# A split-precision feed-forward whose first product is taken in seven block products instead of eight

## The diff under test

The first feed-forward matrix is no longer taken 16 pairs of output tiles at 96 matmuls each. Two pairs stay plain; the other fourteen take the pair of output tiles x even and odd contraction tiles x two token halves as a 2x2 block product in seven block products of 4 tiles x 3 matmuls (84 matmuls). For these VectorE makes four sums of blocks of the activations once (16 tiles of 128x512), and for each pair GpSimd makes four sums of weight blocks. ScalarE now rounds the weights (128x512 pieces, a ring of four), and GpSimd subtracts for the low part. After six of the seven block products VectorE adds a bank of PSUM into a block; ScalarE copies the first. The finished hidden blocks go to DRAM, one megabyte per pair. Then the second matrix is taken over all 4096 hidden features in 32 plain products; the hidden rows come back from DRAM and are split by ScalarE and VectorE a few products ahead. The residual hT is written to DRAM before the norm scales it in place, and read back before the second matrix.

```diff
+        HID = FF // (2 * P)
+        KP = 4
+        PROD = (1, 6, 2, 7, 5, 4, 3)
+        BANK = {1: 0, 2: 0, 6: 1, 7: 1, 4: 1, 5: 2, 3: 2}
+        OPENS = (1, 6, 5)
+        PLAIN = 2
+        SEQ = [(g, i) for g in range(PLAIN, HID) for i in range(7)]
...
+        fraw = [sb(f"fraw{x}", [P, 2 * KP, 2 * P], F32, R + 28 + 8 * x) for x in range(2)]
+        NS = 4
+        fw_h, fw_l = sb("fw_h", [P, NS, KP, P], F32R, R + 44), sb("fw_l", [P, NS, KP, P], F32R, R + 52)
+        wsum = sb("wsum", [P, KP, P], F32, K0 + 1)
+        blocks = [sb(f"blocks{x}", [P, 4, 512], F32, R + 60 + 8 * x) for x in range(2)]
...
+        def w_source(w):
+            if w >= NP:
+                n, half = divmod(w - NP, 2)
+                return draw[n % 2][:, KP * half:KP * half + KP]
+            if w < W0:
+                n, half = PIECE[w]
+                return fraw[n // 2][:, KP * half:KP * half + KP, n % 2 * P:(n % 2 + 1) * P]
+            g, i = SEQ[w - W0]
+            return {1: wt(g, 0, 0), 6: wt(g, 0, 0), 2: wt(g, 0, 1), 7: wt(g, 1, 0), 5: wsum[:], 4: wt(g, 1, 1),
+                    3: wt(g, 0, 1)}[PROD[i]]
...
+        def operand(t, b):
+            x, i = place(t, b)
+            return op_h[x][:, i], op_l[x][:, i]
+        def raw_f(t, b):
+            return (hT[:, t] if t < 8 else stage[t % 4])[:, 512 * b:512 * b + 512]
...
+        def store_f(sp, g):
+            if g < PLAIN:
+                sp.wait_ge(f_plain, 2 * g + 2)
+            else:
+                sp.wait_ge(f_done, 3 * (g - PLAIN + 1))
+            sp.dma_start(f_scr[g].rearrange("b p t -> p b t"), blocks[g % 2][:]).then_inc(f_out[g % 2], 16)
 
         def sp_phase7(sp):
-            load_range(sp, N_FFN + 2, N_FOX + 2)
+            for g in range(2):
+                load_w(sp, g)
+            for j in range(8):
+                sp.wait_ge(ps_free, N_OUT1 + j + 1)
+                sp.dma_start(x_scr[:, j], hT[:, j]).then_inc(spill, 16)
+            for g in range(2, HID):
+                sp.wait_ge(fw_lo, 4 * (g - 1) if g - 2 < PLAIN else W0 + at[g - 2, 6] + 1)
+                load_w(sp, g)
+                store_f(sp, g - 2)
+                if g == 10:
+                    sp.wait_ge(o_lo, NX)
+                    for x in range(2):
+                        sp.wait_ge(f_out[x], 32)
+                    sp.dma_start(hT.rearrange("p j (b t) -> p (j b) t", b=2),
+                                 f_scr[0:4].rearrange("g b p t -> p (g b) t")).then_inc(f_first, 16)
...
+            for n in range(2, NDT):
+                sp.wait_ge(fw_lo, NP + 2 * (n - 2) + 2)
+                load_dense(sp, n)
+                for t in after.get(n, ()):
+                    sp.wait_ge(o_lo, NX + 2 * (t - 4) + 2)
+                    load_f(sp, t)
...
+            def low_w(w):
+                pool.wait_ge(fw_hi, w + 1)
+                pool.tensor_tensor(fw_l[:, w % NS], w_source(w), fw_h[:, w % NS].bitcast(F32), ALU.subtract
+                                   ).then_inc(fw_lo, 1)
+            for w in range(W0):
+                low_w(w)
+            for n, (g, i) in enumerate(SEQ, W0):
+                p = PROD[i]
+                if p == 1:
+                    pool.wait_ge(fw_in[g % 2], 16 * (g // 2 + 1))
+                    pool.drain()
+                    pool.tensor_tensor(wsum[:], wt(g, 1, 0), wt(g, 1, 1), ALU.add).then_inc(fw_sum, 1)
+                    pool.drain()
+                    pool.tensor_tensor(wt(g, 1, 0), wt(g, 0, 0), wt(g, 1, 0), ALU.subtract).then_inc(fw_sum, 1)
+                elif p == 6:
+                    pool.drain()
+                    pool.tensor_tensor(wt(g, 0, 0), wsum[:], wt(g, 0, 0), ALU.subtract
+                                       ).then_inc(fw_sum, 1)
+                elif p == 3:
+                    pool.drain()
+                    pool.tensor_tensor(wt(g, 0, 1), wt(g, 0, 1), wt(g, 0, 0), ALU.subtract).then_inc(fw_sum, 1)
+                low_w(n)
+            for w in range(NP, NP + 2 * NDT):
+                low_w(w)
+            split(pool, N_FOX, N_FOX + 2)
...
+            for k in range(KT):
+                if k % KP == 0:
+                    pe.wait_ge(fw_lo, k // 2 + 2)
+                for b in range(2 if k == 0 else 1):
+                    pe.wait_ge(o_lo, b + 1 if k == 0 else k + 2)
+                    for n in range(2):
+                        for c in ((b,) if k == 0 else (0, 1)):
+                            mm = plain_products(pe, n, k, c, k == 0, k == KT - 1)
...
+            for n, (g, i) in enumerate(SEQ, W0):
+                p = PROD[i]
+                if g - 2 < PLAIN:
+                    if p == 1:
+                        pe.wait_ge(f_relu, g)
+                    elif p == 2:
+                        pe.wait_ge(f_act, g - PLAIN + 1)
+                    elif p in (7, 4, 3):
+                        pe.wait_ge(f_dve, dve_reads[g, {7: 1, 4: 3, 3: 4}[p]])
+                elif p == 1:
+                    pe.wait_ge(f_dve, dve_reads[g - 2, 2])
+                elif p == 2:
+                    pe.wait_ge(f_act, g - PLAIN + 1)
+                elif p == 6:
+                    pe.wait_ge(f_dve, dve_reads[g - 2, 5])
+                elif p == 5:
+                    pe.wait_ge(f_dve, dve_reads[g - 2, 6])
+                elif p in (7, 4, 3):
+                    pe.wait_ge(f_dve, dve_reads[g, {7: 1, 4: 3, 3: 4}[p]])
+                pe.wait_ge(fw_lo, n + 1)
+                dst = PS[:, 3 * (g % 2) + BANK[p]]
+                for j in range(KP):
+                    if g == PLAIN and p in SUMS:
+                        pe.wait_ge(o_lo, KT + 1 + KP * SUMS.index(p) + j + 1)
+                    wh, wl = fw_h[:, n % NS, j], fw_l[:, n % NS, j]
+                    xh_, xl_ = op_h[j][:, i], op_l[j][:, i]
+                    for m, (w, x) in enumerate(((wh, xh_), (wh, xl_), (wl, xh_))):
+                        mm = pe.matmul(dst, w, x, start=(p in OPENS and j == 0 and m == 0), stop=(j == KP - 1 and m == 2),
+                                       skip_group_check=True)
+                mm.then_inc(f_mm, 1)
...
+            for n in range(NDT):
+                if n == 1:
+                    pe.wait_ge(f_dve, len(dve_reads))
+                elif n >= 2:
+                    pe.wait_ge(f_dve, len(dve_reads) + n - 1)
+                for k in range(KT):
+                    if k % KP == 0:
+                        pe.wait_ge(fw_lo, NP + 2 * n + k // KP + 1)
+                    t = n // 8 * 8 + k
+                    w = (NP + 2 * n + k // KP) % NS
+                    for b in range(2):
+                        if n % 8 == 0:
+                            pe.wait_ge(o_lo, NX + 2 * t + b + 1)
+                        hi, lo = operand(t, b)
+                        wh, wl = fw_h[:, w, k % KP], fw_l[:, w, k % KP]
+                        for m, (w_, x_) in enumerate(((wh, hi), (wh, lo), (wl, hi))):
+                            mm = pe.matmul(dense_bank(n)[:, 512 * b:512 * b + 512], w_, x_, start=(k == 0 and m == 0),
...
+            def high_w(w):
+                if w >= NS:
+                    act.wait_ge(f_mm, w - NS + 1)
+                if w >= NP:
+                    n = (w - NP) // 2
+                    act.wait_ge(fw_in[n % 2], 8 * HID + 16 * (n // 2 + 1))
+                elif w < W0:
+                    act.wait_ge(fw_in[PIECE[w][0] // 2], 16)
+                else:
+                    g, i = SEQ[w - W0]
+                    act.wait_ge(fw_in[g % 2], 16 * (g // 2 + 1))
+                    if PROD[i] in (6, 7, 5, 3):
+                        act.wait_ge(fw_sum, sums_made[g, PROD[i]])
+                act.activation(fw_h[:, w % NS], w_source(w), ACT.Copy).then_inc(fw_hi, 1)
...
+            def plain_out(n):
+                dst = blocks[n // 2][:, n % 2 * 2:n % 2 * 2 + 2]
+                act.wait_ge(f_mm, plain_piece(n, 1) + 1)
+                act.activation(dst, PS[:, 2 * n:2 * n + 2], ACT.Relu).then_inc(f_relu, 1)
+                act.drain()
+                act.activation(dst, dst, ACT.Square).then_inc(f_plain, 1)
+            for w in range(NS):
+                high_w(w)
+            for k in range(KT):
+                high_rows(k)
...
+            plain_out(0)
+            plain_out(1)
+            high_sums(6)
+            high_w(W0)
+            high_sums(5)
+            plain_out(2)
+            high_w(W0 + 1)
+            high_sums(7)
+            high_sums(4)
+            plain_out(3)
+            high_w(W0 + 2)
...
+                high_w(n + NS - 1)
+                if PROD[i] == 1:
+                    act.wait_ge(f_mm, n + 1)
+                    act.wait_ge(f_out[g % 2], 16 * (g // 2))
+                    act.activation(blocks[g % 2][:, C21], PS[:, 3 * (g % 2)], ACT.Copy).then_inc(f_act, 1)
+                if g == HID - 1:
+                    for t, b in beside_last(i):
+                        high_f(t, b)
...
+            dve.wait_ge(spill, 144)
+            dve.wait_ge(ms_done, 3)
...
+            def sums_x(p):
+                if p == 7:
```

(240 more changed lines are left out.)

105 lines of the change are left out of this document (69 added, 36 removed).

## The computation

```python
h = h + concatenate([attn, gdn]) @ w_out
hn = _rmsnorm(h, norm_ffn_w)
h = h + square(relu(hn @ w_ffn_in)) @ w_ffn_out   # 1024 -> 4096 -> 1024
return _rmsnorm(h, norm_final_w)
```

## The kernel as it stood

| what | before |
|---|---|
| median time (3 runs) | 2536.74 us (2536.14 to 2537.23) |
| profiled execution, its span | 2537.82 us, 2536.0 us |
| TensorE busy, matmuls | 2437.3 us, 13182 |
| VectorE, ScalarE, GpSimd busy | 997.9, 723.1, 691.3 us |
| mean granted TensorE clock | 0.976 |
| one output-tile add of the residual (VectorE, 128x1024 from PSUM) | 1221 ns |

### Profiler output for the unedited kernel

How to read it: one execution, slowest core, us unless ns; L and a number is a source line. 1 busy time by engine, 2 the same in 40 slices (tenths; PEclk the granted TensorE clock), 3 DMA queues, 4 the chain that set the end, 5 groups by cost and what they waited for, 6 DMA issues and landing times.

```text
span 2536.0 us, 33223 instructions
## 1 busy us (share of the span) xinstructions
PE 2437.3 (96%) x13182; PEld 2073.2 (82%) x13182; DVE 997.9 (39%) x1479; ACT 723.1 (29%) x1147; POOL 691.3 (27%) x431
## 2 busy tenths in 40 slices
PE   7999997899899999999999999999999999999997
PEld 5788876899777888888888878988888788888886
DVE  4276625455525312212203343123333343567533
ACT  4144545122412200101001121134543113655121
POOL 2222202344222333333323323221111231121321
PEclk9999998899899999999999989999999999999998
DMA  6722212322331111111111115533431345523422
GB/s 211 211 59 67 68 51 64 90 57 75 116 108 33 50 50 50 50 47 44 50 50 50 50 33 208 151 83 91 118 109 68 118 167 132 142 65 143 150 91 91
DMA packets 257967, 232.11 MB, mean 92 GB/s; under 512 B 43233, under 2 KB 228359, under 8 KB 256312
## 3 DMA queue, kind: packets, MB, share of 16 engines
q1 hardware_dynamic: 234680, 170.65, 23.8%
q10 hardware_dynamic: 23168, 59.81, 6.5%
HBM read 167.41 MB, written 65.11 MB: 92 GB/s over the span
## 4 chain that ended last, share of the span: by engine, by line
PE 91%; DVE 3%; DMA 2%; ACT 1%; issue 1%; POOL 0%; POOLq 0%; DVEq 0%; SPq 0%; ACTq 0%; PEldq 0%; PEld 0%
PE PS L286 40%; PE PS L305 18%; PE PS L1852 4%; PE PS L2509 3%; PE PS L1807 3%; PE PS L2065 2%; PE PS L424 2%; PE PS L1346 2%; PE PS L1340 2%; PE PS L718 1%; PE PS L2054 1%; PE PS L2348 1%; PE PS L696 1%; PE PS L1357 1%; PE PS L706 1%
## 5 line engine op out<-in xcount | busy, mean ns | idle before, releaser
L253 POOL CAST Wh<-Wraw 128x1024 fp32r<-128x1024 f32 x141 | 147.5, 1046 | 1379.9 <-PE PS L286 612.6
L255 POOL TENSOR_TENSOR Wl<-Wraw,Wh 128x1024 fp32r<-128x1024 f32 x141 | 367.5, 2607 | 20.3
L1726 ACT ACTIVATE rbuf<-PS 128x1024 f32<-128x1024 f32 x32 | 32.9, 1028 | 491.1 <-PE PS L286 480.7
L286 PE MATMUL PS<-Fh,Wl 128*128 128x512 f32 x512 | 157.6, 389 | 0.0
L286 PE MATMUL PS<-Fl,Wh 128*128 128x512 f32 x512 | 157.6, 389 | 0.0
L286 PE MATMUL PS<-Fh,Wh 128*128 128x512 f32 x512 | 157.6, 389 | 0.0
L286 PE MATMUL PS<-XAh,Wh 128*128 128x512 f32 x440 | 139.7, 399 | 2.6 <-DVE hT L1661 2.2
L305 PE MATMUL PS<-XAh,Wh 128*128 128x512 f32 x328 | 134.8, 411 | 2.1 <-POOL Wl L255 2.1
L286 PE MATMUL PS<-XAl,Wh 128*128 128x512 f32 x440 | 136.3, 391 | 0.0
L286 PE MATMUL PS<-XAh,Wl 128*128 128x512 f32 x440 | 135.9, 390 | 0.0
L286 PE MATMUL PS<-XBh,Wl 128*128 128x512 f32 x440 | 135.5, 389 | 0.0
(11 more groups left out here) (433 smaller groups left out, 5417.0 us busy)
## 6 DMA issues: line engine op xcount, KB each, us to landing
Wraw<-in_w_in SPq DMA_DIRECT2D x66, 512.0 KB, 4.3
Wraw<-in_w_ffn_in SPq DMA_DIRECT2D x32, 512.0 KB, 4.0
Wraw<-in_w_ffn_out SPq DMA_DIRECT2D x32, 512.0 KB, 4.0
x_scr<-hT SPq DMA_DIRECT2D x2, 4096.0 KB, 14.8
Wraw<-in_w_out SPq DMA_DIRECT2D x16, 512.0 KB, 4.1
gate_scr<-gbuf ACTq DMA_DIRECT2D x16, 512.0 KB, 2.6
gin<-gate_scr ACTq DMA_DIRECT2D x8, 1024.0 KB, 7.0
xtok<-in_x SPq DMA_DIRECT2D x4, 1024.0 KB, 8.2
```

The lines of the kernel that those rows point to most:

```text
L253: pool.tensor_copy(Wh[:, slot], Wraw[:, slot])
L255: pool.tensor_tensor(Wl[:, slot], Wraw[:, slot], Wh[:, slot].bitcast(F32), ALU.subtract).then_inc(w_ready, 1)
L286: mm = pe.matmul(PS[:, 2 * bank + b, :], w[:, slot, k], x[:, b * 512:(b + 1) * 512], start=(c == 0 and m == 0), stop=(c == len(xs) - 1 and ...
```

## Forecast, written ahead of the run

The prediction took TensorE to bound the feed-forward and summed -38.1 for the matmuls, +4 at the start and +3 at the passage to -31, or 2506 us, range 2496 to 2532.

## Timing with the edit

The edit saved 1.2% of the run time.

The changed kernel took 2508.32 us (median of 3 runs, 2505.17 to 2509.33) against 2536.74 us: ratio 0.988, 95% interval 0.9866 to 0.9893, or 28.4 us less. The profiled execution took 2509.33 us, its span is 2507.6 us, 28.4 us under the span before. TensorE's busy time fell from 2437.3 to 2405.6 us, its matmuls from 13182 to 13014, which is 168 less.

What follows compares the result with a forecast made beforehand.

Steps and rivals of the forecast that it cites:

- 168 x 0.227 = 38.1 us: Feed-forward on TensorE: fourteen pairs fall from 96 to 84 matmuls, 0.227 us each, all of the saving on the path.
- 18.4 us: GpSimd's total time in a pair, just under TensorE's 19.1 us, so TensorE stays the bound with small stalls.
- 13.3 for eleven operations: GpSimd in a pair: four sums and seven low parts of 128x512, priced by half of 2412 ns, 13.3 us.
- 1.6 for two turns with ScalarE: GpSimd in a pair: twice it waits for ScalarE to round a sum, about 0.63 us plus signals, together 1.6 us.
- 1 for gaps: GpSimd in a pair: the gaps between its operations may be 1 us.
- 2.5 for delays by VectorE: GpSimd in a pair: four VectorE operations reading two SBUF operands, half of 1225 ns each, add 2.5 us.
- The strongest way to the other side: Block-product pairs: VectorE's PSUM adds delay GpSimd, gaps are larger; 22 us a pair, 41 us back, near 2547; slower 0.12.
- The 4 us at the start: Start of the feed-forward: GpSimd subtracts weights beside VectorE's norm and splitting, which loses 4 us.
- The write of the residual to DRAM: Before the feed-forward: issued at 784.25 with until 790.78 us, which should do; no cost was put in the sum.
- The 3 us at the passage: Passage into the second matrix and its splits from DRAM: may cost 3 us.
- The main term: Feed-forward on TensorE: 168 of 3072 matmuls removed, -38.1 us.
- 31: Whole kernel: the forecast net gain in us, -38.1 + 4 + 3 = -31, giving 2506 us.

## Afterwards

### Why the prediction was right

**The main cause: 168 matmuls fewer on the engine that bounds the feed-forward.** The prediction took 168 x 0.227 = 38.1 us off, all on the path. In the changed kernel the 1176 matmuls of the block products ran in 266.3 us without one wait, at 0.2266 us each. With the twelve matmuls of each pair put back into a bank nobody reads, and nothing else altered, that stage took 38.2 us longer and the kernel 2542.81 us, 1.0016 of the time before, against 0.988 for the change. The order of the two matrices, the trip through DRAM and the moved splitting bring nothing by themselves: with the old count of matmuls they leave the kernel 4 us slower than before.

**GpSimd keeps up, as forecast, though three terms were off.** The prediction summed GpSimd's work in a pair to 18.4 us, of the 19.1 that TensorE takes: 13.3 for eleven operations, 1.6 for two turns with ScalarE, 1 for gaps and 2.5 for delays by VectorE. The trace shows 17.1. An undisturbed operation takes about 1.285 us, so eleven take 14.1; the turns are 1.65 us, the gaps 0.6. The delays are only 0.7 us, in two of the eleven: the third sum (1538 ns against 1290) and the last of the three low parts behind it (1737 ns). The 2.5 us let each of four VectorE operations hold GpSimd for its whole length; but in the kernel before, the median of GpSimd's subtraction, 2412 ns, was close to its least, 2361, and only its worst, 3378, was 1 us longer. One GpSimd addition more in each pair left the time at 2508.13 us; three made it 2541.12 us, and TensorE then waited for the weights. So the margin lies between one and three operations of 1 us.

**The strongest way to the other side did not come, for a reason the trace shows.** That way, a pair of 22 us and a time of 2547, needed VectorE's adds from PSUM to hold GpSimd up. They took 687 ns, each with one input in SBUF and one in PSUM, and a GpSimd sum that began at 967.31 us beside such an add (967.09 to 967.78) took its usual 1.29 us. Three of the four squarings of a pair, with both inputs in SBUF, took 1004 ns in the mean against 0.69 us undisturbed. The Trainium skill, "SBUF — State Buffer", section "SBUF: two separate sides", says that VectorE with two SBUF inputs and a GpSimd operation that reads SBUF exclude each other for a whole instruction, whichever starts first. The trace agrees on both sides: a squaring that began at 970.58 beside a GpSimd operation of 970.00 to 971.30 took 1.26 us, and the GpSimd operation that began at 971.46, before the squaring's end at 971.84, took 1.54 us. Each was lengthened by 0.13 to 0.15 us less than the time for which the two overlap (0.57 of 0.72 us, 0.25 of 0.38).

```profile
970.00 1.30 POOL L1847 TENSOR_TENSOR fw_l<-fraw,fw_h 128x512 fp32r<-128x512 f32 x1
...
970.58 1.26 DVE L2150 SCALAR_TENSOR_TENSOR blocks<-blocks 128x512 f32<-128x512 f32 x1
...
973.31 0.69 DVE L2150 SCALAR_TENSOR_TENSOR blocks<-blocks 128x512 f32<-128x512 f32 x1
```

**The 4 us at the start were too many: 1.9.** The prediction gave 4 us to the start of the feed-forward, where it expected GpSimd's subtractions to slow VectorE's norm and split, tile by tile. GpSimd made four of them at 787.75 to 793.4, mostly while TensorE spread the norm over the partitions, and then none until 808; VectorE's tiles followed each other at about 2.33 us, where it had been 2.50 before. The write of the residual to DRAM, issued at 783.79 us, was in time, as the prediction took it to be. What was lost is 0.7 us (the first matmul came 12.89 us after the last residual add began, against 12.18; VectorE's first scaling now stands behind both halves of the spread row, at 792.09 us, where it had started at 790.78 behind the first), and 1.2 us of clock: twelve matmuls at a spacing of 0.43 us, half speed, where six had been.

**The 3 us at the passage were about 4, and not for the reason given.** The prediction gave 3 us to the passage into the second matrix and the splits of hidden rows. What stopped TensorE there, for 2.49 us, was the order of SyncE's queue: the load of the weights of the third product of the second matrix was issued only at 1121.76 us, behind a wait for the store of the last hidden blocks, although its buffer was free by 1108 us, and it then landed slowly, in 8.71 us, among full DMA engines. Behind the stop six matmuls ran at half clock, 1.2 us, which makes 3.7 us. With that load issued ahead of the store, at 1108.33 us, the stop vanished and the feed-forward took 661.21 us in place of 665.27, 4.1 us less.

**About 4 us were not foreseen: the clock after the feed-forward.** The column sums and the root of the next norm came 1.3 us later after the last matmul (11.04 against 9.73 us, granted clock 0.71 and 0.78 around them). And at 2293 us, in a stage that the change does not touch, twelve matmuls took 5.49 us in place of 3.02. Here are the stretches around them, first of the changed kernel, then of the one with the twelve matmuls of each pair put back (window, length, busy time and count of TensorE, its weight loads, VectorE, ScalarE, GpSimd, then granted clock, DMA share, GB/s):

```profile
2292.00:2298.00 6.00, 4.61 (x11) 3.66 (x12) 3.61 (x4) 5.90 (x15) 0.00 (x0) 0.56 0.68 221
2298.00:2304.00 6.00, 5.75 (x31) 4.65 (x29) 3.69 (x5) 1.77 (x2) 0.00 (x0) 0.88 0.51 207
```

```profile
2328.00:2334.00 6.00, 4.62 (x24) 3.94 (x25) 4.21 (x5) 5.90 (x15) 0.00 (x0) 1.00 0.65 213
```

TensorE had waited 2.80 us in the first kernel and 2.81 in the second for the same operation of VectorE; in the first the granted clock of the next 6 us was 0.56, mostly the lower of its two levels, 1.2 GHz; in the second it stayed at 2.4. This cost 2.8 us of the distance to the kernel before, where it did not fall either. The wait's length alone cannot be the reason. With the weight load issued ahead the same wait, 2.81 us, was followed by six of the twelve matmuls at half clock and six at full; with one GpSimd addition more, again behind 2.81 us, the first six ran at full clock or nearly so and the last six at half. The Trainium skill, "TensorE: Matmul & The Clock Gate", section "What's actually happening", says that the chip looks at TensorE's activity on a schedule that does not start anew with a kernel, so that the moment of a change depends on when the work falls; that would make such a fall a matter of timing, and that the fall moves from run to run along the same matmuls fits it. No run here tells this from another reason, and it stays open.

The sum by the two profiles: 38.1 less 0.7 and 1.2 at the start, 3.7 at the passage, 1.3 behind the feed-forward and 2.8 in the later stage is 28.4 us, and so much do the spans differ. That it meets to the tenth is chance, since differences of 0.3 to 0.5 us in both directions are left out (the last residual add, for one, begins 0.46 us earlier than before). The main term and the bound were right; that 31 came so near 28.4 is partly luck: the start was priced 2.1 us too high, which covers nearly half of the 0.7 us more at the passage and the 4.1 us of clock behind it that were not in the sum.

### What to carry to other kernels

Where matmuls run back to back, leaving some out gains their count times their spacing, provided that the engines which prepare operands stay under the new time: here GpSimd needs 17.1 of 19.0 us, one operation of 1 us more cost nothing, and three more cost 32 us. Add that engine's turns with its neighbours and its collisions to its busy time, and read the spare time from its waits for released buffers. At a passage between stages look at the order of the load queue: here a load that could have started earlier stood behind a wait for an unrelated store, and issuing it ahead of that store took 4.1 us off the feed-forward.

### What the runs showed that I had not expected

An addition on GpSimd whose two inputs are the same 128x512 tile took 1040 ns, one with two different tiles about 1290 ns; I had priced both alike.

The same wait of TensorE, 2.80 and 2.81 us long ahead of the same matmuls, was followed by half clock in one kernel (twelve matmuls in 5.49 us) and by full clock in the other (3.02 us). In the second matrix a stop of 2.49 us was followed by six matmuls at half clock, and in the kernel with one GpSimd addition more a longer one, of 3.22 us, by none. A difference of 1 to 3 us between two kernels can thus come from the clock, in a stage that nobody changed; what decides it is not shown here.
